# A bound on the weight loads in flight at the end of a streamed trunk

**Profile.** One profiled execution on the slowest core, in us unless ns is written; L12 is line 12 of the kernel. 1 busy time (PEld: TensorE's weight loads), 2 busy tenths in 40 slices (PEclk: granted clock), 3 DMA queues, 4 the chain that ended last, 5 costly groups with the idle time before them and its releaser, 6 DMA issues.

```text
span 364.6 us, 4215 instructions; the slowest of 8 cores (357.6 to 364.6 us)
## 1 busy us (share of the span) xinstructions
PE 345.6 (95%) x1670; PEld 236.6 (65%) x1670; DVE 191.7 (53%) x259; ACT 178.5 (49%) x220; POOL 10.5 (3%) x18
## 2 busy tenths in 40 slices
PE   8899999999899999999999999799998899999994
PEld 6899888888688888888888683223376533333342
DVE  2469799777887888789698853311132111000002
ACT  3585668486698787687787634021222011101002
POOL 0110310000000000000000000100000000000000
PEclk9999999999998888888888888688899999999999
DMA  7999999999999999999999999999999799999970
GB/s 186 303 331 340 346 334 328 350 336 329 338 343 331 343 344 347 347 331 341 336 348 346 326 357 326 332 339 342 348 337 342 240 311 335 334 349 311 345 273 29
DMA packets 18203, 117.17 MB, mean 321 GB/s; under 512 B 2148, under 2 KB 3300, under 8 KB 4616
## 3 DMA queue, kind: packets, MB, share of 16 engines
q1 hardware_dynamic: 17592, 116.42, 94.7%
q10 hardware_dynamic: 592, 0.49, 0.5%
HBM read 116.38 MB, written 0.26 MB: 320 GB/s over the span
## 4 chain that ended last, share of the span: by engine, by line
PE 85%; DMA 5%; DVE 4%; ACT 2%; SPq 2%; issue 1%; DVEq 0%; ACTq 0%
PE ps L998 41%; PE ps L1041 23%; DMA w_raw<-in_weights 5%; PE ps L1057 4%; PE ps L1243 2%; PE ps L1256 2%; PE ps L1279 2%; PE ps L1293 2%; PE ps L1019 2%; PE ps L1342 2%; DVE w_lo L641 1%; PE ps L1142 1%; ACT w_hi L403 1%; PE ps L1104 1%; PE ps L1127 1%
## 5 line engine op out<-in xcount | busy, mean ns | idle before, releaser
L641 DVE SCALAR_TENSOR_TENSOR w_lo<-w_raw,head,w_hi 128x1024 fp32r<-128x1024 f32 x64 | 80.0, 1293 | 12.6 <-ACT w_hi L403 12.2
L403 ACT ACTIVATE w_hi<-w_raw,head 128x1024 fp32r<-128x1024 f32 (+1 forms) x64 | 70.3, 1139 | 12.7 <-PE ps L998 7.4
L639 DVE TENSOR_TENSOR w_lo<-w_raw,w_hi 128x1024 fp32r<-128x1024 f32 x40 | 47.7, 1222 | 8.6 <-ACT w_hi L403 8.4
L1041 PE MATMUL ps<-w_raw,a_f 128*64 128x512 f32 x192 | 46.0, 631 | 0.4 <-DVE a_f L871 0.4
L403 ACT ACTIVATE w_hi<-w_raw 128x1024 fp32r<-128x1024 f32 x40 | 41.2, 1057 | 8.6 <-PE ps L998 8.6
L998 PE MATMUL ps<-w_hi,a_hi 128*128 128x512 f32 x96 | 32.9, 425 | 1.5 <-DVE a_lo L656 1.5
L998 PE MATMUL ps<-w_hi,a_lo 128*128 128x512 f32 x96 | 32.4, 420 | 0.0
L998 PE MATMUL ps<-w_lo,a_hi 128*128 128x512 f32 x96 | 32.4, 419 | 0.0
L1041 PEld LDWEIGHTS ps<-w_raw,a_f 128*64 128x64 f32 x192 | 13.8, 143 | 27.4 <-issue 26.5
L915 DVE SCALAR_TENSOR_TENSOR x_f<-ps,rstd_sq,x_f 128x512 f32<-128x512 f32 x1 | 0.8, 750 | 45.4 <-PE ps L1041 45.4
L998 PEld LDWEIGHTS ps<-w_hi,a_hi 128*128 128x128 f32 x96 | 19.6, 208 | 5.7 <-DVE a_lo L656 2.0
(11 more groups left out here) (238 smaller groups left out, 464.2 us busy)
## 6 DMA issues: line engine op xcount, KB each, us to landing
w_raw<-in_weights SPq DMA_DIRECT2D x106, 1024.0 KB, 20.3
w_raw<-in_single_weights SPq DMA_DIRECT2D x4, 512.0 KB, 29.0
mem_t<-in_mem_t SPq DMA_DIRECT2D x2, 512.0 KB, 9.6
w_raw<-in_first_weights SPq DMA_DIRECT2D x2, 256.0 KB, 7.1
x<-in_x_block SPq DMA_DIRECT2D x1, 512.0 KB, 12.1
w_raw<-in_last_weights SPq DMA_DIRECT2D x1, 384.0 KB, 25.0
x_f<-x ACTq DMA_DIRECT2D x2, 128.0 KB, 8.8
consts<-in_tables SPq DMA_DIRECT2D x1, 129.5 KB, 15.5
```

The lines of the kernel that those rows point to most:

```text
L403: act.activation(w_hi[:, s % HI_RING, columns], w_raw(c)[:, columns], ACT.Copy, scale=1.0 if g is None else gain(g, i)).then_inc(whi_ready, 1)
L639: dve.tensor_tensor(w_lo(c), w_raw(c), high, ALU.subtract).then_inc(wlo_ready, 1)
L641: dve.scalar_tensor_tensor(out=w_lo(c), in0=w_raw(c), scalar=gain(g, i), in1=high, op0=ALU.mult, op1=ALU.subtract).then_inc(wlo_ready, 1)
L1041: ins = pe.matmul(ps[n * OWN:(n + 1) * OWN, bank, :], lhs(i), w_raw(c)[:, n * HALF:(n + 1) * HALF], start=begins and i == 0, stop=ends and ...
```

**Old kernel.**

| what | number |
|---|---|
| time, median of 3 runs | 368.85 us (362.66, 371.53, 368.85) |
| profiled execution, its time | 366.44 us |
| its span, slowest core (core 2) | 364.6 us, mean granted TensorE clock 0.914 |
| core 3 | 364.2 us, clock 0.914 |
| core 6, core 0 | 362.0 us at 0.994, 359.8 us at 0.993 |
| PE busy on core 2 | 345.6 us (95% of the span) |
| DMA on core 2 | 117.17 MB, 321 GB/s on average |
| core 6, 320 to 340 us | PE busy 13.16 of 20 us, DMA share 1.00, 338 GB/s |
| core 6, 340 to 350 us | PE busy 5.82 of 10 us, DMA share 0.84, 288 GB/s |
| core 6, TensorE's waits for loaded weights, 180 us to the end | 13.5 + 1.8 us |
| store of 128 KB on core 2, issue to landing | 1.8 us |

**Computes.**

```python
for i in range(DEPTH):
    h = rmsnorm(x, norm_mix_g[i])
    ...
    h = rmsnorm(x, norm_mem_g[i])
    m = rmsnorm(mem, norm_memkv_g[i])
    x = x + mem_attention(h, m, mem_w_q[i], mem_w_kv[i], mem_w_o[i])
    h = rmsnorm(x, norm_ffn_g[i])
    x = x + squared_relu_mlp(h, ffn_w1[i], ffn_w2[i])
return rmsnorm(x, final_norm_g)
```

**Patch.** From pair 77 on SyncE waits, before it issues a pair, until an earlier pair has landed: pair n - 3, and from pair 95 on pair n - 2. Only landings of pairs 77 and later are waited for, so the first such wait stands ahead of pair 80. For the single loads at the end a wait stands ahead of each chunk.

```diff
+BOUNDED_FROM, CLOSE_FROM = PAIRS - 32, PAIRS - 14
+
+
+def chunks_in_flight(n):
+
+    return 4 if n >= CLOSE_FROM else 6
...
+            def landed(c):
+
+                if c >= 2 * BOUNDED_FROM:
+                    sp.wait_ge(*loaded(c))
+
             def pair(n):
                 slot, taken, _ = PLAN[n]
+                landed(2 * n + 1 - chunks_in_flight(n))
                 if taken:
 
                     sp.wait_ge(chunk_done, taken)
                 if 2 * n in SINGLE:
                     chunk(2 * n)
+                    if n > 0:
+                        landed(2 * n + 2 - chunks_in_flight(n))
                     (last_chunk if n == PAIRS - 1 else chunk)(2 * n + 1)
                 else:
                     sp.dma_start(raw_slots[slot][:], d["weights"][n]).then_inc(w_loaded[slot], 16)
```

**After the run.** Run time went up by 2.1%.

The changed kernel is slower by about 2%: 370.98 us (median of 6 runs, 369.57 to 372.25) against 366.25 us (6 runs, 362.66 to 371.85), and run for run 1.0207 times as long (95% interval 1.0159 to 1.0255); whether it is more than 2%, the interval leaves open. The ratio leaves out disturbed runs of either kernel (three of 368.85 us and more before, one of 371.88 us after), so it is not the quotient of the two medians.

The account below looks back on a forecast made before the run. It took the slowest core to be bound by weight loads (up to 3.9 us gained) or, with a lowered clock, by TensorE (nothing gained); runs before, 362.7 to 371.5 us, held both kinds. Forecast: 365 us, between 358.5 and 371.

Parts of the forecast that it names:

- The last two pairs must have landed almost together with pair 106, so 3.9 us go: Core 6's end: pairs 106 to 108 computed in one 5.79 us run; landing one by one would leave 1.9 us.
- Sixteen engines spread over many pairs: Weight loads: 33.5 us from issue to landing, about eleven pairs, so engines can spread and a pair lands with its slowest.
- A core with a lowered clock gains and loses nothing: Core 2, clock 0.914: TensorE runs gapless from 345.64 to 358.2 us, so bounding the queue takes nothing from it.
- The strongest way to the other side: Two in flight leave gaps: 7.5 us per two pairs instead of 6.2, 9.1 us over fourteen; slower by over 2%: 0.07.
- The sum: Whole kernel: up to 3.9 us gained if the slowest core waits for weights, nothing if its clock is lowered.
- the 2.6 us that it used: Time for one issue of a pair load, counted in the 7.5 us for every two pairs with two in flight.

**Why the prediction was wrong.**

**Main cause.** Two pairs in flight are too few. A pair is issued only when the pair two before it has landed on the slowest of sixteen engines; one pair is then left in the queue, and engines run dry before the new one reaches them: from 315 to 340 us they were busy for 0.933 of the time instead of 0.997. Pairs 95 to 106, those with two in flight, landed every 3.52 us instead of 3.11 (means over the cores), and the last 2 MB, single loads of 0.5 MB under a tighter bound of 1.5 MB, took 8.07 us instead of 5.42: the last landing came 6.8 us later and the kernel took 1.0207 times as long. Undoing only this step, with three pairs in flight kept to the end and up to 2.5 MB of the single loads, brought 363.06 us, 0.9981 times the kernel before (0.9959 to 1.0002); making only this step, with no bound earlier, cost 1.0190. With the bound lifted at the four single loads alone the ratio was 1.0104; with their waits kept and the pairs at their old pace again (each loaded as its even and its odd partitions, three pairs in flight) it was 1.0055. So these four waits carry between a quarter and a half of the loss, and the pairs the rest.

**"The last two pairs must have landed almost together with pair 106, so 3.9 us go": wrong, and the first of the two steps that failed.** It read a timeline row of 48 matrix products over 5.79 us, which followed the wait for pair 106, as work on three pairs that had already landed. The engines' own counts say that on core 6, which ran at full clock, pair 106, the last whole pair, landed at 350.0 us and the four single loads at 351.2, 352.4, 353.7 and 355.0 us: the row was keeping pace with loads, with waits too short to split it. The products on the last pair ended 0.8 us after the last landing, at 355.8 us, and not 5.8 us after it, and from that landing to the end of the kernel it took 7.0 us on that core before and 7.2 after. There was nothing behind the last landing to save.

**"Sixteen engines spread over many pairs": right in kind, but its gain was paid for.** On core 6 the first engine had done pair 106 at 341.0 us and the last at 350.0 us, nine us or three pairs apart; the bound cut this to 2.2 us (349.8 to 352.0), and on the cores' mean from 6.4 to 1.8. The Trainium skill, DMA: Bandwidth & Descriptors, section "Why a DMA increments its semaphore by 16 and not by 1", says that a load runs on up to sixteen engines which finish independently and are counted by the semaphore; the trace agrees, with these nine us. The spread does cost something at the end, where early engines stand idle: with three in flight to the end, which cut the spread of pair 94 on core 6 from 9.2 us to 2.4, the engines of that core moved 1.1 MB more from 340 to 356 us. But to bring them in step the long queue had to be drained first, and from 250 to 280 us they moved 1.2 MB less. The two came out about even, and the kernel's time stayed (0.9981). The prediction counted neither.

**"A core with a lowered clock gains and loses nothing": wrong.** In the run profiled after the change the slowest core had a mean granted clock of 0.910, from 285 us its chain was loads, and from 340 us on TensorE waited 4.4 us for them. Before, the slowest core, with a clock of 0.914, had no wait for weights at the end, but not much room either: its last load landed at 356.0 us, and the products on it ended at 358.2.

**The strongest way to the other side was what happened, and leaving it out of the sum is the second step that failed.** The sum put the rate lost under the bound at nothing. As a rival the prediction named gaps of an underfed queue, 0.65 us for each of fourteen pairs or 9.1 us, and gave a chance of 0.07 to a time slower by over 2%. Measured were 0.41 us for each of twelve pairs and 2.65 us over the last two, loaded as single chunks, 7.6 us together. That the rival's 9.1 us came near is partly luck, as its terms were off: an issue takes 0.33 us with two or three pairs in flight, and most of the 2.6 us that it used was the wait behind about eleven queued pairs.

**What two in flight lacks.** With each pair loaded in two halves, the even partitions and the odd ones, with the same 2 MB in flight but a new half issued while 1.5 MB were queued, the step was 3.21 us; with 3 MB in flight the same halves took 3.04. So about two thirds of the loss is the late issue, which left engines idle (share 0.933, and 0.997 with the halves), and a third goes with 2 MB as such, through packets that took 397 to 402 ns on the mean for 8 KB instead of 378 to 384. Chunks of 0.5 MB say the same of the cap: 3.39 us for two with 2 MB in flight, 3.16 with 3 MB. The reason for the longer packets was not found, and as earlier issue also means more bytes in flight on the mean, no run tells whether the two parts have one cause.

**What to carry to other kernels.**

Before bounding a queue, compare issue to landing with the transfer time at full rate: three loads of 1 MB in 9.0 us kept 3.0 us a load, two in 6.9 us did not, and loads that wait for a landing need what is queued at that moment to last until the new one starts. A spread of engines over several loads costs time at the end, where the early ones stand idle, but a bound that removes it has to drain the queue first: here 1.1 MB were won and 1.2 MB lost on core 6. Look at where each single wait points: waits on chunks three back let only 1.5 MB be in flight where waits on pairs two back allowed 2 MB. A merged timeline row behind a wait is no proof that all its operands were there: look at the landings.

**What the runs showed of the hardware that was not expected.**

- A load onto 64 neighbouring partitions moves at 220 GB/s on the mean of the eight cores with all engines busy, and an 8 KB packet then takes 600 ns on the mean instead of 384; the same half on every other partition ran at 327 GB/s with two pairs in flight and 345 with three. The Trainium skill, SBUF — State Buffer, section "Door 1: The DMA port swizzle", says that partitions 0 to 63 reach eight of sixteen ports, and 64 to 127 the other eight; from its 435 GB/s for all sixteen an estimate for eight is 218 GB/s. The trace agrees with 220.
- Slow DMA engines catch up once the fast ones are done: before the change the last 2 MB after pair 106 landed in 5.4 us on the cores' mean, where two steps of 3.11 us would be 6.2. From 330 us on a 4 KB packet took 192 ns on the mean in stretches with at least fourteen engines at work, and 159 ns in those with at most eight.
- Chunks of 0.5 MB with 4 KB packets cost little when 3 MB are in flight: 3.16 us for two, against 3.09 for a pair.
